# Selections two steps at a time over 112 sums, keys decoded by exclusive or and minimum; 14 row pairs moved ahead of the spread of gates

## The edit

- A selection handles two steps at once. The first replacement works in place on the scores, and the operations of the four halves are interleaved.
- Of the 16 x 16 sums only 112 are formed: 4 rows of 16 and 12 rows of 4.
- Keys are decoded with 16-bit codes: the wanted place is worked out from the position, an exclusive or with all 16 codes and a minimum give the code that matches, whose low 7 bits are the key. For the dense steps the low bits are taken once, for all 16, in `logits`.
- `REST_PAIRS` goes from 30 to 44 and `X_PAIRS` from 22 to 8, so 14 pairs move from the spread to the stretch ahead of it.
- Gathered steps are selected in pairs, at the places of the new `TOP_PAIR`.

```diff
 YO_PAIRS, TAIL_PAIRS = 44, 48
 TOP_PAIRS = 8
 NORM_PAIRS = 6
-REST_PAIRS = 30
-TOP_LATE, TOP_SOON, LATEST = 46, 53, 116
-X_PAIRS = (22, 0)
+REST_PAIRS = 44
+STEP_PAIR = 2
+TOP_ROWS, TOP_COLS = 4, 4
+CANDS = TOP_ROWS * TOPK + (TOPK - TOP_ROWS) * TOP_COLS
+KEY_BITS, ROW_BITS = 7, 11
+X_PAIRS = (8, 0)
 V_PAIRS = (100, PAIRS_IN - TAIL_PAIRS - NORM_PAIRS - TOP_PAIRS - REST_PAIRS - sum(X_PAIRS) - 100)
 SUM_FROM = TAIL_PAIRS + NORM_PAIRS + TOP_PAIRS + REST_PAIRS - LAG
 SUMMED = range(SUM_FROM, SUM_FROM + X_PAIRS[0])
...
 AHEAD_AT = {BATCHES // 8 + k * BATCHES // AHEAD: k for k in range(AHEAD)}
 FIRST_TOPS = 6
-TOP_PAIR = {TOPK * (s - 2) + TOP_AT: s for s in range(2, GN)}
-TOP_PAIR = {TOP_LATE if s == 4 else TOP_SOON if s == 5 else TOPK * 5 if s == 7 else LATEST if s == 8 else p: s for p, s in TOP_PAIR.items()}
+TOP_PAIR = {6: 2, 48: 4, 70: 6, 116: 8, 134: 10, 166: 12, 198: 14}
 YO_UNITS = 24
 HELD, EXP_AT = 48, 40
 
...
 
-        s12b = early[:, 0:256]
-        cand = early[:, 256:512].rearrange("p (a b) -> p a b", a=TOPK)
-        candb = early[:, 512:768].rearrange("p (a b) -> p a b", a=TOPK)
-        pick = early[:, 768:1280].rearrange("p (x k a) -> p x k a", x=2, k=TOPK)
-        v12, i12 = sb("v12", [P, 2, TOPK]), sb("i12", [P, 2, TOPK], U32)
-        best, pos = sb("best", [P, STEPS, TOPK]), sb("pos", [P, TOPK], U32)
-        ab = sb("ab", [P, 2, TOPK], U32)
-        iota_f, iota_u = sb("iota_f", [P, TOPK]), sb("iota_u", [P, TOPK], U32)
+        cand = early[:, 0:STEP_PAIR * CANDS].rearrange("p (s c) -> p s c", s=STEP_PAIR)
+        pick = early[:, 256:768].bitcast(U16).rearrange("p (s x k a) -> p s x k a", s=STEP_PAIR, x=2, k=TOPK)
+        sines_2 = early[:, 768:1280].rearrange("p (b n) -> p b n", b=2)
+        found = early[:, 768:800].bitcast(U16).rearrange("p (s x k) -> p s x k", s=STEP_PAIR, x=2)
+        codes = early[:, 800:832].bitcast(U16).rearrange("p (s x k) -> p s x k", s=STEP_PAIR, x=2)
+        wanted = early[:, 832:848].bitcast(U16).rearrange("p (s k) -> p s k", s=STEP_PAIR)
+        quarter = early[:, 848:880].bitcast(U32).rearrange("p (s k) -> p s k", s=STEP_PAIR)
+        place, skip = [early[:, lo:lo + 32].rearrange("p (s k) -> p s k", s=STEP_PAIR) for lo in (880, 912)]
+        keys_raw = early[:, 1024:1280].bitcast(U16).rearrange("p (n x k) -> p n x k", n=DN, x=2)
+        v12, i12 = sb("v12", [P, STEP_PAIR, 2, TOPK]), sb("i12", [P, STEP_PAIR, 2, TOPK], U32)
+        best, pos = sb("best", [P, STEPS, TOPK]), sb("pos", [P, STEP_PAIR, TOPK], U32)
+        iota_z = sb("iota_z", [P, 2, TOPK], U32)
         iota_x = sb("iota_x", [P, KEYS, BI], F16)
-        e12 = sb("e12", [P, 2, TOPK])
         keys_of = sb("keys_of", [P, 2, DN, TOPK])
         experts = sb("experts", [P, GN, TOPK], U32)
...
                 if p < GN * TOPK:
                     if p % TOPK == 0:
-                        pool.wait_ge(expert_ready, p // TOPK + 1)
+                        pool.wait_ge(expert_ready, p // TOPK // STEP_PAIR + 1)
                     u_row(*divmod(p, TOPK))
                 if p >= LAG:
...
                     if p in TOP_PAIR:
-                        gates_of(TOP_PAIR[p])
+                        for s in range(TOP_PAIR[p], TOP_PAIR[p] + STEP_PAIR):
+                            gates_of(s)
 
             def table_acts(e):
...
-            def top_halves(s):
-
-                if s < GN:
-                    wait_done(dve, ("SC", s // HEADS, s % HEADS, s // HEADS))
-                else:
-                    wait_done(dve, ("SC", 1, s % HEADS, 0))
-                half = lambda t, x: t[:, x * KEYS:(x + 1) * KEYS]
+            def top_halves(first):
+
+                steps = range(first, first + STEP_PAIR)
+                for s in steps:
+                    if s < GN:
+                        wait_done(dve, ("SC", s // HEADS, s % HEADS, s // HEADS))
+                    else:
+                        wait_done(dve, ("SC", 1, s % HEADS, 0))
+                halves = [(i, x, score_of(s)[:, x * KEYS:(x + 1) * KEYS]) for i, s in enumerate(steps) for x in range(2)]
+                replaced = []
                 for r in range(2):
-                    lo, hi = 8 * r, 8 * r + 8
-                    src = score_of(s) if r == 0 else s12b
-                    c.link(*[nc.vector.max(v12[:, x, lo:hi], half(src, x)) for x in range(2)])
-                    c.add(*[nc.vector.max_index(i12[:, x, lo:hi], v12[:, x, lo:hi], half(src, x)) for x in range(2)])
-                    if r == 0:
-                        c.add(*[nc.vector.match_replace(half(s12b, x), v12[:, x, lo:hi], half(src, x), LOWEST)
-                                for x in range(2)])
+                    top = slice(8 * r, 8 * r + 8)
+                    known = []
+                    for n, (i, x, src) in enumerate(halves):
+                        if r == 1:
+                            dve.wait_ge(dve_step, replaced[n])
+                        c.add(nc.vector.max(v12[:, i, x, top], src))
+                        known.append(c.value())
+                    for (i, x, src), value in zip(halves, known):
+                        dve.wait_ge(dve_step, value)
+                        c.add(nc.vector.max_index(i12[:, i, x, top], v12[:, i, x, top], src))
+                    for i, x, src in halves if r == 0 else ():
+                        c.add(nc.vector.match_replace(src, v12[:, i, x, top], src, LOWEST))
+                        replaced.append(c.value())
+
+            def top_pairs(first):
+
+                steps = slice(first, first + STEP_PAIR)
+                c.wait()
+                wide = cand[:, :, 0:TOP_ROWS * TOPK].rearrange("p s (a b) -> p s a b", a=TOP_ROWS)
+                narrow = cand[:, :, TOP_ROWS * TOPK:CANDS].rearrange("p s (a b) -> p s a b", b=TOP_COLS)
+                c.add(nc.vector.tensor_tensor(
+                    wide, v12[:, :, 0, 0:TOP_ROWS].unsqueeze(3).broadcast_to([P, STEP_PAIR, TOP_ROWS, TOPK]),
+                    v12[:, :, 1, :].unsqueeze(2).broadcast_to([P, STEP_PAIR, TOP_ROWS, TOPK]), ALU.add))
+                c.add(nc.vector.tensor_tensor(
+                    narrow, v12[:, :, 0, TOP_ROWS:TOPK].unsqueeze(3).broadcast_to([P, STEP_PAIR, TOPK - TOP_ROWS, TOP_COLS]),
+                    v12[:, :, 1, 0:TOP_COLS].unsqueeze(2).broadcast_to([P, STEP_PAIR, TOPK - TOP_ROWS, TOP_COLS]), ALU.add))
+                summed = c.value()
+                c.add(nc.vector.tensor_tensor(codes, i12[:], iota_z[:].unsqueeze(1).broadcast_to([P, STEP_PAIR, 2, TOPK]),
+                                              ALU.add))
+                dve.wait_ge(dve_step, summed)
+                for r in range(2):
+                    top = slice(8 * r, 8 * r + 8)
+                    known = []
+                    for i in range(STEP_PAIR):
+                        c.add(nc.vector.max(best[:, first + i, top], cand[:, i, :]))
+                        known.append(c.value())
+                    for i in range(STEP_PAIR):
+                        dve.wait_ge(dve_step, known[i])
+                        c.add(nc.vector.max_index(pos[:, i, top], best[:, first + i, top], cand[:, i, :]))
+                    for i in range(STEP_PAIR if r == 0 else 0):
+                        c.add(nc.vector.match_replace(cand[:, i, :], best[:, first + i, top], cand[:, i, :], LOWEST))
                     c.wait()
-
-            def top_pairs(s):
-
-                c.link(nc.vector.tensor_tensor(cand, v12[:, 0, :].unsqueeze(2).broadcast_to([P, TOPK, TOPK]),
-                                               v12[:, 1, :].unsqueeze(1).broadcast_to([P, TOPK, TOPK]), ALU.add))
-                flat = lambda t: t.rearrange("p a b -> p (a b)")
-                for r in range(2):
-                    lo, hi = 8 * r, 8 * r + 8
-                    src = flat(cand if r == 0 else candb)
-                    c.link(nc.vector.max(best[:, s, lo:hi], src))
-                    c.add(nc.vector.max_index(pos[:, lo:hi], best[:, s, lo:hi], src))
-                    if r == 0:
-                        c.add(nc.vector.match_replace(flat(candb), best[:, s, lo:hi], src, LOWEST))
+                c.add(nc.vector.tensor_scalar(quarter, pos[:], 2, None, ALU.logical_shift_right))
+                shifted = c.value()
+                c.add(nc.vector.tensor_scalar(place, pos[:], float(1 << KEY_BITS), None, ALU.mult))
+                dve.wait_ge(dve_step, shifted)
+                c.add(nc.vector.tensor_scalar(skip, quarter, 12.0 * (1 << KEY_BITS), -192.0 * (1 << KEY_BITS),
+                                              ALU.mult, ALU.add))
+                if first < GN:
+                    nc.vector.tensor_scalar(neg_max[:, steps], best[:, steps, 0], -1.0, None, ALU.mult
+                                            ).then_inc(best_ready, 1)
+                c.wait()
+                c.link(nc.vector.scalar_tensor_tensor(out=wanted, in0=skip, scalar=0.0, in1=place, op0=ALU.max,
+                                                      op1=ALU.add))
+                for i in range(STEP_PAIR):
```

(53 more changed lines are left out.)

## The program it belongs to

```python
q = (xt @ w_pq).reshape(n_tok, PEER_HEADS, 2, PEER_HALF)
s1 = jnp.einsum('thc,kc->thk', q[:, :, 0], sub_keys1)
s2 = jnp.einsum('thc,kc->thk', q[:, :, 1], sub_keys2)
v1, i1 = lax.top_k(s1, PEER_TOPK)
v2, i2 = lax.top_k(s2, PEER_TOPK)
cand = (v1[..., :, None] + v2[..., None, :]).reshape(n_tok, PEER_HEADS, PEER_TOPK * PEER_TOPK)
sc, ic = lax.top_k(cand, PEER_TOPK)
e1 = jnp.take_along_axis(i1, ic // PEER_TOPK, axis=-1)
e2 = jnp.take_along_axis(i2, ic % PEER_TOPK, axis=-1)
experts = (e1 * PEER_KEYS + e2).reshape(n_tok, PEER_HEADS * PEER_TOPK)
gate = jax.nn.softmax(sc, axis=-1)
act = jax.nn.gelu(jnp.einsum('tkd,td->tk', u_tab[ec], xc), approximate=False)
y = jnp.einsum('tk,tkd->td', gc * act, v_tab[ec])
```

## The kernel as it stood

| what | before |
|---|---|
| median of 3 runs | 1769.19 us (1766.45 to 1770.88) |
| profiled execution | span 1772.8 us |
| PE busy | 1675.0 us (94%) |
| DVE busy | 1192.7 us (67%) |
| POOL busy | 648.8 us (37%) |
| moved by DMA | 510.53 MB, mean 288 GB/s |

### Its profile

One profiled execution on the slowest core, in us unless ns is written; L12 is line 12 of the kernel. 1 busy time (PEld: TensorE's weight loads), 2 busy tenths in 40 slices (PEclk: granted clock), 3 DMA queues, 4 the chain that ended last, 5 costly groups with the idle time before them and its releaser, 6 DMA issues.

```text
span 1772.8 us, 18585 instructions
## 1 busy us (share of the span) xinstructions
PE 1675.0 (94%) x6812; PEld 1165.1 (66%) x6812; DVE 1192.7 (67%) x2477; ACT 233.5 (13%) x487; POOL 648.8 (37%) x536
## 2 busy tenths in 40 slices
PE   6999999989999788999998999999999999999996
PEld 6588878986655475788887666666666666444442
DVE  4253148222378869999886998877967767866666
ACT  1101024201112102211211221101101011000000
POOL 1000000000146733111764445557456565685440
PEclk9999999999999898999999999999999999999998
DMA  7713400674579986466998888999999999999995
GB/s 235 241 45 101 142 30 1 205 240 149 183 247 348 395 290 250 145 218 195 377 409 340 259 263 295 411 409 409 410 410 410 410 409 410 396 410 409 409 390 212
DMA packets 211623, 510.53 MB, mean 288 GB/s; under 512 B 14488, under 2 KB 109721, under 8 KB 210213
## 3 DMA queue, kind: packets, MB, share of 16 engines
q0 software_dynamic: 74672, 271.55, 40.2%
q1 hardware_dynamic: 136860, 237.79, 37.8%
HBM read 497.71 MB, written 16.29 MB: 290 GB/s over the span
## 4 chain that ended last, share of the span: by engine, by line
PE 68%; DVE 18%; DMA 10%; issue 2%; POOL 1%; ACT 0%; SPq 0%; DVEq 0%; ACTq 0%
PE ps L692 67%; DMA arena<-in_v_tab_dram 4%; DMA arena<-in_w_in_dram 3%; DMA arena<-in_v_tab_dram,experts 2%; DVE arena L1426 2%; DVE arena L1452 2%; DVE arena L1411 1%; DVE i L1345 1%; DMA arena<-in_w_mem_kv_dram 1%; PE ps L704 1%; DVE pos L1360 1%; DVE v L1344 1%; DVE best L1359 1%; DVE arena L1415 1%; DVE arena L1492 1%
## 5 line engine op out<-in xcount | busy, mean ns | idle before, releaser
L692 PE MATMUL ps<-arena 128*128 128x256 f32 (+5 forms) x5848 | 1506.3, 419 | 52.4 <-DMA arena<-in_w_in_dram 11.1
L692 PEld LDWEIGHTS ps<-arena 128*128 128x128 f32 (+2 forms) x5848 | 1018.2, 189 | 527.1 <-issue 284.5
L654 POOL DMA_INDIRECT arena<-in_u_tab_dram,experts x256 | 339.6, 1326 | 731.9 <-DVE dots L1426 408.4
L1452 DVE SCALAR_TENSOR_TENSOR arena<-arena,coef 128x1024 f32<-128x1024 f32 x232 | 298.9, 1288 | 114.0 <-DMA arena<-in_v_tab_dram,experts 113.5
L1426 DVE CUSTOM_DVE_ANT_0 arena<-arena 128x1024 f32<-128x1024 f32 x256 | 311.9, 1222 | 79.0 <-DMA arena<-in_u_tab_dram,experts 78.7
L666 POOL DMA_INDIRECT arena<-in_v_tab_dram,experts x256 | 298.8, 1167 | 167.2 <-DVE arena L1452 99.2
L967 ACT ACTIVATE arena<-ps 128x256 f32<-128x256 f32 (+2 forms) x212 | 89.1, 426 | 672.1 <-PE ps L692 632.6
L967 ACT ACTIVATE arena<-ps,bT 128x128 f32<-128x128 f32 (+2 forms) x68 | 36.5, 537 | 308.0 <-PE ps L692 307.9
L1309 DVE TENSOR_TENSOR arena<-arena,ps 128x128 f32<-128x128 f32 (+1 forms) x32 | 13.4, 418 | 82.5 <-PE ps L692 68.7
L647 POOL DMA_DIRECT2D arena<-in_ln_g_dram x1 | 0.6, 550 | 142.9 <-PE ps L692 142.9
L692 PE MATMUL ps<-hT_low,w_high 128*128 128x512 f32 x128 | 50.0, 391 | 0.0
(11 more groups left out here) (132 smaller groups left out, 795.4 us busy)
## 6 DMA issues: line engine op xcount, KB each, us to landing
arena<-in_u_cols_dram SPq DMA_DIRECT2D x128, 512.0 KB, 6.8
arena<-in_v_tab_dram SPq DMA_DIRECT2D x128, 512.0 KB, 6.8
arena<-in_w_in_dram SPq DMA_DIRECT2D x37, 1024.0 KB, 5.7
arena<-in_w_o_dram SPq DMA_DIRECT2D x8, 1024.0 KB, 12.2
arena<-in_w_pq_dram SPq DMA_DIRECT2D x8, 1024.0 KB, 5.2
gates_kept<-arena SPq DMA_DIRECT2D x16, 512.0 KB, 5.5
arena<-gates_kept SPq DMA_DIRECT2D x8, 1024.0 KB, 10.2
beta_copies<-beta_rows SPq DMA_DIRECT2D x1, 4608.0 KB
```

What stands on the lines that cost most here:

```text
L654: nc.gpsimd.indirect_dma_start(out=u_ring[:, n % ROWS, :], out_offset=None, in_=u_tab[0], in_offset=bass.IndirectOffsetOnAxis(ap=experts[: ...
L692: return nc.tensor.matmul(dst, lhsT, rhs, start=start, stop=stop, skip_group_check=True)
L1452: nc.vector.scalar_tensor_tensor(out=y_acc, in0=row, scalar=by, in1=y_acc, op0=ALU.mult, op1=ALU.add).then_inc(v_used, 1)
```

## A guess before measuring

VectorE and DMA were taken to bound this part in turn, TensorE behind the spread. Shares +22 us, spread -17, perhaps -7 for 16-bit operands: about -2 us, so 1767 us, range 1754 to 1780.

## Measured

The kernel needs nearly the same time, 0.34% more.

| what | before | after |
|---|---|---|
| median of 5 runs each | 1766.73 us (1766.12 to 1770.88) | 1774.08 us (1772.55 to 1777.0) |
| ratio after to before, 95% interval | | 1.0034 (1.0022 to 1.0046) |
| span of the profiled execution | 1772.8 us | 1775.2 us |
| VectorE busy | 1192.7 us | 1140.6 us |
| TensorE busy | 1675.0 us | 1650.2 us |

The kernel is slower, by 7.3 us in the medians and 0.34% by the ratio, although VectorE has 52 us less to do.

The account below looks back on a forecast made before the run.

Parts of the forecast that it names:

- The premise that VectorE is the fuller engine: In the spread: VectorE full (92.93 of 100 us), so TensorE products of the moved pairs leave a path VectorE fills more.

## Review

### Why the prediction was wrong

1767 us was forecast and 1774.08 measured. The time is inside the range of 1754 to 1780, but the direction is wrong: about no change with a lean to faster was forecast, and the kernel is slower by 0.34%.

The main cause: the change moves 14 row pairs ahead of a point where TensorE waits for the shares of the dense gates, and there was room there for seven. With the new selections and none of the moves, the kernel took 1762.14 us, and VectorE had the shares 24.9 us before TensorE, at work on its table blocks, asked for them. With 7 of the 14 pairs moved it took 1757.13 us. With all 14 it takes 1774.08 us: the shares come 49.6 us later than with none, TensorE waits 21.0 us for them, and the spread starts 26.3 us later and returns 11.6. The prediction added up what the shares lose and what the spread returns, and did not ask up to where a moved pair costs nothing.

Point by point:

- Selections were to save 3.1 us for two steps, 25 us in eight rounds (a round is two dense selections and one row pair). Too low: a round shrank by 5.2 us, 42 in eight. The passes over fewer sums save 2.3 us (1.5 counted), the decoding 1.7 (1.4 counted), the sums 0.4 (0.3 counted), and the search through the halves, which was taken to save nothing, 0.9; the small operations cost 0.1 more. One maximum over 112 was sized well (266 ns against an estimate of 280). In the passes and the halves the operations of the two steps are interleaved; what that alone is worth was not measured.
- Fourteen pairs were to cost 36 us of DMA time, two thirds of what the selections release (16 us) were to come back, and the joint selection of steps 4 and 5 was to add 2: the shares 22 us later. The sum was near: 18.0 us later at the start of the spread, against a second trace of the kernel before. It was near by luck, because two errors cancel. The selections, with the joint one in it, bring the shares 31.3 us forward (two traces of the kernel before differ by 4.0 us there) where 14 (16 less 2) were counted, and a pair costs 3.5 us where 2.6 were. The price is above the pair's own bytes because other traffic shares the DMA; as an estimate, between 919 and 969 us, the two times of the shares, DMA moved 409 GB/s x 50 us = 20.4 MB, the 14 pairs are 14.7, so some 5.8 MB were other traffic, table blocks above all.
- The spread was to give back 17 us, fourteen dot products. It gave 11.6. The dot products did leave: 1.14 us each from start to start, 16 us. But VectorE's wait for the spread's products rose from 11.3 to 15.5 us. TensorE puts a table block behind four of the batches; in the changed kernel VectorE waits some 1.95 us behind each of the four, in the kernel before behind two. That less of VectorE's own work now covers these blocks is a reading of the two timelines, not tested by itself. The premise that VectorE is the fuller engine held for the stage, not for these batches.
- Perhaps 7 us more were to come if 16-bit operands pass faster. Nothing came: exclusive or over 512 16-bit elements takes 687 ns, against 692 for the 32-bit comparison, and the reduction of 1024 takes 1219 where 512 took 686. The f16 comparison that the gain was read off (2048 in 1220 ns) has all its operands contiguous in the innermost dimension; the exclusive or broadcasts the wanted place along it with step 0. The Trainium skill, in "VectorE: DVE Perf Modes", section "What auto-detection actually checks", wants every tensor 16-bit with step of one element for the doubled rate, and its table in "The perf-mode tier table" gives a reduction no faster mode at all. Both rows here agree with it. No run here separates the step from the other differences between the two operations.
- Behind the spread cheaper selections were to be worth nothing, with as many pairs left. Right: from the last product of the spread to the end it is 682.0 us in the kernel before and 681.7 in the changed one.

The steps that failed are thus the two returns, the spread (17 forecast, 11.6 measured) and the 16-bit gain (7 forecast, none measured). By the measured terms the sum is +18.0 - 11.6 = +6.4 us where +22 - 17 - 7 = -2 was forecast, and the medians say +7.3.

What was ruled out: that the new selections cost time themselves (alone they make the kernel faster, ratio 0.9958), and that VectorE's new wait of 9.7 us for a Gelu is the main loss (with the Gelu placed earlier that wait is gone, TensorE still waits 20.6 us, and the kernel takes 1773.29 us; a part of a few us is not excluded). With the old selections the same move of 14 pairs gave 1797.97 us, so the move is what costs, and the selections pay for most of it. The two parts do not add up: against the kernel before, the selections alone gave -6.8 us and the move alone +29.0, together +7.3. Alone, most of what the selections free ends as idle time ahead of TensorE's blocks.

### What to carry to other kernels

Work that is moved ahead of a meeting of two engines is free only up to the room there: measure how long the earlier engine stands idle at the meeting (25.4 us here, with no pair moved) and what one unit costs in that stretch with the traffic that shares it (3.5 us for a row pair, not the 2.6 of its own bytes), and move as many as fit, seven (1757.13 us, against 1762.14 with none and 1774.08 with 14). When a change frees time and spends it in the same stretch, run the freeing part alone first. What a stage returns is not the busy time taken out of it (16 us here) but that less the new waits for the other engine (4.2 us; 11.6 came back).

### What the runs showed of the hardware that was not expected

TensorE's wait for the shares costs more than its length. Stretches of 5 us of the changed kernel (TensorE busy, granted clock, DMA share, GB/s):

```profile
945.00:950.00 5.00, 3.00 (x14) 1.00 1.04 414
950.00:955.00 5.00, 0.00 (x0) 0.64 1.03 409
955.00:960.00 5.00, 0.00 (x0) 0.50 1.02 406
...
965.00:970.00 5.00, 0.98 (x5) 0.50 1.03 412
970.00:975.00 5.00, 5.00 (x21) 0.81 1.03 409
```

The transposes with which its work begins again at 969.0 us:

```profile
L710 PE MATMUL ps<-ident,keys_of x4: 421/421/477, 969.0 to 969.9; 128*128 128x128 f32 x4
```

In the idle stretch the granted clock falls to 0.50, the level of 1.2 GHz. It is still 0.50 in the first us of work and 0.81 on average in the next 5; these transposes take 421 ns each, against 272 ns with seven pairs moved, where the clock stays at 1.00. The Trainium skill, in "TensorE: Matmul & The Clock Gate", section "What's actually happening", says that an idle TensorE falls to 1.2 GHz and that activity releases it again; the rows agree. From the first transpose to the first product of the spread it is 14.4 us in the changed kernel and 12.9 with seven pairs moved, some 1.5 us more; what the granted clock takes there is near that, as an estimate (1 - 0.50) x 0.98 + (1 - 0.81) x 5 = 1.4 us. The kernel before, whose wait is 3.3 us, pays as much: 14.6 us, with a granted clock of 0.68 between 950 and 955 us.

A vector minimum over 16-bit data gains nothing from the type. Two reductions of 32-bit data, sums, first in the kernel before, then in the changed one:

```profile
L1376 DVE TENSOR_REDUCE keys_of<-early 128x32 f32<-128x512 f32 x15 | 10.3, 686 | 0.5
```

```profile
L1436 DVE TENSOR_REDUCE gate_sum<-gate x1: 412/412/412, 967.8 to 967.8; 128x16 f32<-128x256 f32 x1
```

From 256 to 512 elements that is 274 ns, 1.07 ns an element, which carried on to 1024 would be 1234 ns; the minimum over 1024 16-bit elements takes 1219 ns.
